# Joined: the recurrence's block tiles made half a pair earlier, and the differential attention as one row of 32 units

**Trace summary.** One profiled execution on the slowest core, in us unless ns is written; L12 is line 12 of the kernel. 1 busy time (PEld: TensorE's weight loads), 2 busy tenths in 40 slices (PEclk: granted clock), 3 DMA queues, 4 the chain that ended last, 5 costly groups with the idle time before them and its releaser, 6 DMA issues.

```text
span 4130.4 us, 44862 instructions
## 1 busy us (share of the span) xinstructions
PE 3833.3 (93%) x18324; PEld 3018.0 (73%) x18324; DVE 1994.5 (48%) x3392; ACT 1368.3 (33%) x2435; POOL 345.8 (8%) x355
## 2 busy tenths in 40 slices
PE   8999998799899999899889799999999999999999
PEld 6878787555686778787656577787877766667887
DVE  5353444333455443534323367556944556654432
ACT  4232332233324322323223333433233443443322
POOL 2111111000121111111100042000000000000000
PEclk9999999899999999999999899999999999999999
DMA  3111111111122111111111022543333322324443
GB/s 139 52 60 43 62 52 51 41 54 49 58 95 74 62 51 52 52 52 62 41 41 62 31 92 88 150 125 103 126 103 95 129 95 98 106 84 148 138 140 112
DMA packets 88301, 337.48 MB, mean 82 GB/s; under 512 B 25504, under 2 KB 25888, under 8 KB 55200
## 3 DMA queue, kind: packets, MB, share of 16 engines
q1 hardware_dynamic: 88096, 334.61, 24.4%
HBM read 303.12 MB, written 31.46 MB: 81 GB/s over the span
## 4 chain that ended last, share of the span: by engine, by line
PE 81%; DVE 13%; ACT 4%; issue 1%; DMA 1%; SPq 0%; DVEq 0%; ACTq 0%
PE bank L150 79%; DVE qrs L175 2%; DVE weights_lo L158 2%; PE bank L153 2%; DVE mix L158 1%; ACT weights_hi L191 1%; ACT L191 1%; DVE mix L175 1%; DVE t L175 1%; DVE c_powers L158 1%; DVE carried L166 0%; ACT mix L191 0%; DMA ld_bc<-in_bc 0%; ACT qrs L191 0%; DVE qrs L163 0%
## 5 line engine op out<-in xcount | busy, mean ns | idle before, releaser
L150 PE MATMUL bank<-xhi,weights_hi 128*128 128x512 f32 x3072 | 1299.4, 423 | 94.5 <-DVE weights_lo L158 48.8
L150 PE MATMUL bank<-xhi,weights_lo 128*128 128x512 f32 x3072 | 1214.8, 395 | 0.0
L150 PE MATMUL bank<-xlo,weights_hi 128*128 128x512 f32 x3072 | 1211.8, 394 | 0.0
L158 DVE TENSOR_TENSOR weights_lo<-weights,weights_hi 128x512 fp32r<-128x512 f32 x976 | 687.9, 710 | 1072.1 <-ACT weights_hi L191 1068.9
L191 ACT ACTIVATE weights_hi<-weights 128x512 fp32r<-128x512 f32 x976 | 607.2, 627 | 1146.3 <-PE bank L150 1143.5
L150 PEld LDWEIGHTS bank<-xhi,weights_hi 128*128 128x128 f32 x3072 | 587.9, 191 | 241.9 <-issue 77.2
L150 PEld LDWEIGHTS bank<-xhi,weights_lo 128*128 128x128 f32 x3072 | 584.2, 190 | 130.7
L150 PEld LDWEIGHTS bank<-xlo,weights_hi 128*128 128x128 f32 x3072 | 587.9, 191 | 105.7 <-issue 10.0
L150 PEld LDWEIGHTS bank<-mix 128*128 128x128 f32 x1792 | 232.9, 192 | 45.1 <-ACT mix L191 18.1
L150 PE MATMUL bank<-mix 128*128 128x128 f32 x1792 | 238.2, 276 | 21.5 <-ACT mix L191 13.5
L158 DVE TENSOR_TENSOR mix<-mix,bank 128x512 f32<-128x512 f32 x232 | 158.6, 685 | 153.2 <-PE bank L150 151.9
(11 more groups left out here) (378 smaller groups left out, 4289.1 us busy)
## 6 DMA issues: line engine op xcount, KB each, us to landing
weights<-in_wide SPq DMA_DIRECT2D x244, 1024.0 KB, 4.9
small_w<-in_narrow SPq DMA_DIRECT2D x10, 1024.0 KB, 4.9
spill<-cos SPq DMA_DIRECT2D x36, 256.0 KB, 2.0
spill<-sin SPq DMA_DIRECT2D x36, 256.0 KB, 2.0
head<-spill SPq DMA_DIRECT2D x32, 256.0 KB, 3.6
gate<-spill SPq DMA_DIRECT2D x32, 256.0 KB, 2.6
x_scratch<-mix SPq DMA_DIRECT2D x16, 256.0 KB, 5.7
ld_bc<-in_bc SPq DMA_DIRECT2D x16, 256.0 KB, 3.0
```

Source lines behind the costliest of these rows:

```text
L150: return Nothing() if self.e is None else self.e.matmul(o, lhsT, rhs, start=start, stop=stop)
L158: return Nothing() if self.e is None else self.e.tensor_tensor(o, a, b, op)
```

**Old kernel.**

- time, median of 3 runs (lowest, highest): 4132.14 us (4131.44, 4135.24)
- the profiled execution: time, span: 4132.07 us, 4130.4 us
- mean granted TensorE clock: 0.971 of full speed
- busy: PE, DVE, ACT, POOL: 3833.3, 1994.5, 1368.3, 345.8 us
- chain that ended last, share of the span: PE 81%, DVE 13%, ACT 4%, others 2%

**Task.**

```python
    def step(state, inp):
        r_t, w_t, k_t, v_t, a_t, b_t = inp
        sa = jnp.einsum('bhvk,bhk->bhv', state, a_t)
        state = (state * w_t[:, :, None, :] + sa[..., None] * b_t[:, :, None, :]
                 + v_t[..., None] * k_t[:, :, None, :])
        return state, jnp.einsum('bhvk,bhk->bhv', state, r_t)
```

```python
        s = jnp.einsum('bqhcd,bkhcd->bhcqk', q_blk, k).astype(jnp.float32) * scale
        s = jnp.where(causal, s, -jnp.inf)
        p = jax.nn.softmax(s, axis=-1)
        w = p[:, :, 0] - lam * p[:, :, 1]
        return jnp.einsum('bhqk,bkhe->bqhe', w.astype(v.dtype), v)
    ...
        attn = rms_norm(attn, subln_gain[l]) * (1.0 - lam_init)
        y_att = attn.reshape(bsz, seq, D_ATT) * jax.nn.silu(z_att)
```

**Modification.**

**The block tiles.** `blocks_vector`, `blocks_scalar` and `blocks_gpsimd` take the block tiles out of the head of each half. Those of half 0 are made in the prelude. Those of half 1 are made in half 0, on DVE right behind GT, on ACT behind the copy of U, on POOL behind the levels, each with a wait for the last reader of the tiles on PE (RK, vtok). In the prelude the subtraction cum_before moves from behind DVE's reciprocal to right behind the scan, ACT makes the three exponentials and a_scaled in one go, ka moves up behind kk, and the steps of the previous pair's norm and the weaves are spread differently; there are 17 half grains as before. PE's own order in the recurrence is the same.

```diff
         def rwkv_takes_vector(V, l, j, half):
             u = l, j, half
             m3 = [P, HC, P]
             meet_before(V, *u)
-            for h in range(2):
-                r = halves(h)
...
-                V.stt(abd[r, :, 64 * h:64 * h + 64], flat(kk), -1.0, flat(rw_prev), MUL, MUL).then_inc(*VR.step("a", *u, h))
-                V.wait_ge(VR.after("ka", l, j))
-                V.tt(bbd[r, :, 64 * h:64 * h + 64], flat(t1), flat(rw_inv), MUL).then_inc(*VR.step("b", *u, h))
...
             V.tt(GT, bank("G", C), rch[:, half * HC:half * HC + HC, :], ADD).then_inc(*VR.step("G", *u))
+            if half == 0:
+                blocks_vector(V, l, j, 1)
...
+        def blocks_vector(V, l, j, half):
+
+            u = l, j, half
+            if half:
+                V.wait_ge(PR.after("RK", l, j, 0))
...
                 V.scan(cum, reset.rearrange("p a b -> p (a b)"), t2, MUL, ADD).then_inc(*VR.step("cum", l, j))
+                V.wait_ge(VR.last())
+                V.tt(rw_prev, cum, t2, SUB).then_inc(*VR.step("cum_before", l, j))
                 weave(V, 2)
                 V.wait_ge(SR.after("k_root", l, j))
                 V.recip(t1, t1).then_inc(*VR.step())
                 V.wait_ge(VR.last())
                 V.tt(kk, kk, t1, MUL).then_inc(*VR.step("kk", l, j))
-                V.wait_ge(VR.last())
-                V.tt(t1, cum, t2, SUB).then_inc(*VR.step("cum_before", l, j))
                 weave(V, 2)
```

```diff
-            weave(T, 12)
-            for h in range(A_H):
...
+        UNITS = [(h, i) for h in range(A_H) for i in range(QT)]
...
+            weave(T, 4)
+            head_tensor(T, 0)
+            weave(T, 8)
+            for u, (h, i) in enumerate(UNITS):
+                q_t, k_t = sets[h % 4][1:3]
+                n_s = P * (i + 1)
+                for c in range(2):
...
+                if i == 2:
+                    if h:
+                        output_vector(V, h - 1)
+                    if h + 1 < A_H:
+                        head_vector(V, h + 1)
...
+            n, k_t = h % 2, sets[h % 4][2]
+            V.wait_ge(SR.after("root", "q", h))
+            V.recip(q_root[n], q_root[n]).then_inc(*VR.step())
...
+            V.wait_ge(SR.after("root", "k", h))
+            V.recip(krs, krs).then_inc(*VR.step())
+            V.wait_ge(VR.last())
+            V.wait_ge(VR.after("gains"))
+            V.stt(k_t, k_t, gain[:, 1:2], krs, MUL, MUL).then_inc(*VR.step("k_normed", h))
```

More of the change, by code:

```diff
@@ L992, in rwkv_gpsimd, with blocks_gpsimd @@
             meet(Q, "rwkv", l)
+        def blocks_gpsimd(Q, l, j, half):
+            if half:
+                Q.wait_ge(PR.after("RK", l, j, 0))
+            for h in range(2):
+                r = halves(h)
+                flat = slice(C * HC * half, C * HC * (half + 1))
+                Q.wait_ge(VR.after("k", l, j))
+                Q.wait_ge(GR.last())
+                Q.tt(kbd[r, :, 64 * h:64 * h + 64], kx[r, flat].rearrange("p (a b) -> p a b", b=C),
+                     rw_inv[r, flat].rearrange("p (a b) -> p a b", b=C), MUL).then_inc(*GR.step("kb", l, j, half, h))
         def norm_others(U, l, j):
@@ L1377, in rwkv_scalar, with blocks_scalar @@
             meet(E, "rwkv", l)
+        def blocks_scalar(E, l, j, half):
+            if half:
+                E.wait_ge(PR.after("vtok", l, j, 0))
+            for h in range(2):
+                r = halves(h)
+                E.wait_ge(GR.after("blocks_zero", l))
+                E.wait_ge(VR.after("mixed", l, j))
+                E.act(vbd[r, :, 64 * h:64 * h + 64], vv[r, C * HC * half:C * HC * (half + 1)].rearrange("p (a b) -> p a b", b=C),
+                      ACT.Copy).then_inc(*SR.step("v", l, j, half, h))
         def rwkv_takes_scalar(E, l, j, half):
@@ L1381, in rwkv_takes_scalar @@
             meet_before(E, *u)
[L1382 to L1386, removed]
             def bank(name, *more):
@@ L2185, in diff_others @@
             weave(U, 12)
-            for h in range(A_H):
[L2187 to L2194, removed]
+            for h, i in UNITS:
+                weave(U, 6)
+                if i == QT - 1:
+                    diff_until(U, h + 3)
+                    if head is not None and h + 3 < A_H:
+                        head(h + 3)
+            weave(U, 8)
         def diff_sync(Y):
@@ L2200, in head @@
             def head(h):
[L2201 to L2205, removed]
+                diff_until(Y, h)
+                if h > 3:
+                    Y.wait_ge(VR.after("y_att", h - 4))
                 for n, name in enumerate(("v", "q", "k", "z")):
-                    reload(Y, (name, h), sets[h % 2][n], HEADS[h % 2], h)
@@ new lines, in output_tensor @@
+        def output_tensor(T, h):
+            b, freed = side.take(VR, "y_att", h)
+            T.wait_ge(freed)
+            T.wait_ge(VR.after("o_normed", h))
+            for i in range(QT):
+                t = T.tr(b[:, P * i:P * i + P], osb[h % 2][:, P * i:P * i + P], ident)
+            t.then_inc(*PR.step("o_turned", h))
+        def diff_scalar(E):
+            for h in range(3):
+                diff_until(E, h)
+            squares_scalar(E, 0)
+            weave(E, 4)
+            head_scalar(E, 0)
+            weave(E, 4)
@@ L2312, in diff_scalar @@
[L2312 to L2322 removed]
+                if u > 1:
+                    output_scalar(E, u - 2)
@@ L2328, in diff_vector @@
-            weave(V, 12)
+            for h in range(3):
+                diff_until(V, h)
+            weave(V, 4)
             V.wait_ge(LAMBDAS.after("lam"))
```

385 lines of the change are left out of this document (228 added, 157 removed).

**Forecast.** PE was taken as the bound: its work, idle waits and half-clock losses. From 4132.07 us, −21.0 − 6.8 (half 1) − 4 (half 0) − 41 (differential attention) = −73 gave 4059 us; 8-in-10 range 4044 to 4090.

**After the run.** New time over old: 0.9867, so faster.

The changed kernel takes 4079.14 us (median; 4077.49 to 4082.87) beside 4133.69 us for the kernel before on the same chips: ratio 0.9867, 95% interval 0.9852 to 0.9882. It is faster by 55 us, where 73 were forecast; 4079 lies inside the range given (4044 to 4090), but 20 us above the forecast of 4059. The profiled execution took 4077.65 us, its span is 4075.9 us, 54.5 us less than the 4130.4 of before.

A forecast was written before the change was run, and what follows sets the result against it.

The forecast's parts named there:

- (b): Differential attention: thin transposes and two-column squares lower the clock, one drop a head giving 4073 us, two 4086; chance 0.12.
- (c): Differential attention gains only in part: k's reciprocal makes a split late in each head, 4089 us, or half, 4074; chance 0.17.
- (e): Half 1: the blocks' wait is replaced by one for atok's or LT's bank, attention as forecast, 4087 us; chance 0.05.
- Half 1: Eight boundaries between recurrence halves: PE's wait for bbd goes, −21.0 us, and half clock behind four of them, −6.8 us.
- Differential attention: Head waits, their half clock, small split waits, the uncovered end and some PE work go: −41 us in sum.
- I cost it at nothing: Differential attention's start: twelve head loads ahead of the next weight fetch cost nothing, or one wait of 2 to 4 us.
- Half 0: Preludes and first halves, both layers: 14.6 us gained, 10.2 lost to half clock, net −4 us, bounds +5 and −15.
- LT can come earlier by 1.4 us: Second pair: LT gains 1.15 us plus some DVE idle time; all four pairs 7.3 us a layer, 14.6 for both.
- 1.7 us at half clock behind it: Behind the new wait at LT, about 5 us in three of four pairs, half clock costs 6 × 1.7 = 10.2 us.
- The bound of +5: Preludes and first halves: slower end if DVE's order makes a split late, a third of 3.35 us in five of eight pairs.
- (d): Differential attention: PE waits for the chain in each of 32 units, 138 us less the 73, 4197 us; chance 0.04.
- (a): Preludes: the waits and half clock go entirely as the bonus product ends 1 to 2 us sooner, 4046 us; chance 0.13.

**Why the prediction was right, and where it was not.**

That 4079 lies inside the range is in part luck. The forecast's own spread ended at 4068, and the part of the range above it was there for the rivals (b), (c) and (e), none of which came. What filled it is the half 0 of the forecast itself, and the clock.

**Half 1**: right in mechanism and in size, -28.0 for -27.8, wait and half clock each where they were read.

**Differential attention**: right, -39.8 for -41. The step that failed is the small one, "I cost it at nothing": the first head's loads do come late, 2.4 us, and the 8 us behind that wait run at a clock of 0.60. I had looked at the fetch behind the loads, and not at the transposes of v that stand four half grains behind their issue where twelve stood before. That this place is the cause is read from the order of the program; no kernel was run with the transposes later.

**Half 0**: the sign was wrong, +10 for -4, and this is most of the 18 us that are missing. The frame of the step was right: LT waits for the bank of the bonus product, 5.78 to 6.38 us in three of four pairs where about 5 were expected, and the waits for splits came back there. Two terms failed:
- "LT can come earlier by 1.4 us", and 14.6 us in all. In the second pair it came earlier by nothing, and in the four pairs of the first layer, counted from the k norm's matmul, by 0.1, 0.05, 1.4 and 0.6 us where 1.1, 1.4, 2.6 and 2.2 were forecast; both layers make 5.7 us. I measured DVE's chain from the start of its reciprocal (19.8 us, 18.5 after) and took that start as given. It is 15.6 us behind the k norm's matmul now, where it was 13.2: in front of it stands a split, and its weights_hi stands behind the three exponentials that ACT now makes in one go. And the blocks, moved to beside POOL's rr and kbd, cost 3.7 us in place of 1.7. Each was removed by an edit that brought LT forward (k's reciprocal first, 1.5 and 2.8 us in two of three pairs; POOL behind, 2.1 us).
- "1.7 us at half clock behind it". It was 1.5 to 3.0 us a pair, and the six stretches from LT to the end of half 0 became 11.9 us longer in place of 10.2: I took the price from waits of 2.0 and 2.6 us, and this wait is 5.8 us. With the bonus product moved, three of the six pairs have no half clock there.

The rest of the +10 are some 3 us in the preludes ahead of the k norm's matmul, where the waits are the same before and after and only the clock differs.

The bound of +5 was too narrow, and it didn't follow from its own basis either: a third of 3.35 us in five pairs is 5.6 us, and -4 + 5.6 is +1.6. Nor does the spread of 4050 to 4068 follow from the bounds that it names, which make 4046 to 4072. And the chance of 0.03 for no measurable change belongs to no rival: (d) holds 0.04 and is spent on slower.

**Code that was not changed** got 3.5 us slower, by the clock alone: PE's waits in it are 0.6 us shorter than before. No term allowed for that.

**The rivals**: (a) did not come, though the kernel that moves the bonus product shows that its premise was to be had with one edit. (b) is refuted: clock 1.00 over 395 us with 7 of the 8 groups of two-column matmuls in it. The Trainium skill, page "TensorE: Matmul & The Clock Gate", section "Part 4: PE-mode transpose", says that transposes don't count as busy work in the way matmuls do; in this stretch, with transposes in every unit, nothing of it shows in the clock. (c), (d) and (e) did not come: no unit waits, and half 1 has no new wait.

**What to carry to other kernels.**

When a wait's cause is removed, ask which instruction releases the next resource and where it stands in its engine's queue; here a bank of PSUM, held until DVE reached a product that stood behind unrelated work, took back all that the removed waits for splits had given, and moving that one product ahead of the unrelated work gave 36 us with no work saved. Read a chain from a point that the change doesn't move, not from a start that it may delay, and look at what runs beside an instruction in its new place. Price half clock behind a wait as a range that includes nothing, and take a part that moves the time by a few us to be shown only when its own wait, and not only the clock, moved in the trace. A sum of nothing can hide a gain in one place and a loss in another: compare pair by pair.

**What the runs showed of the hardware.**

**DVE and POOL at once.** In the change the 16 instructions abd of half 0 take 1.51 us (the first of a pair) or 0.84 (the second), and the 16 of half 1, made while POOL is idle, 0.40 to 0.42. With POOL kept behind them in three of four pairs, those of these pairs take 0.41 and 0.42 too. This agrees with the Trainium skill, page "SBUF — State Buffer", section "Who interferes with whom": a DVE instruction with two inputs in SBUF and a POOL instruction that reads SBUF lock each other out. The one at 268.82 took 1.51 us beside POOL's rr, in place of 0.41.

**The clock behind nearly the same wait is not the same.** The stretch from the second layer's last wait for kpe to the first of the state space branch has the same code in all kernels. PE's waits in it sum to 62.8 us before and 62.2 after, and over all kernels to between 62.2 and 64.3. Two kernels (start to end us, busy PE, PEld, DVE, ACT, POOL, PEclk), before and after:

```profile
2068.39:3002.13 933.74, 870.95 (x3706) 653.71 (x3706) 530.89 (x1108) 312.46 (x548) 71.14 (x57) 0.97 0.29 92
```

```profile
2050.49:2987.71 937.22, 875.01 (x3707) 656.27 (x3707) 530.97 (x1108) 312.34 (x548) 71.11 (x57) 0.96 0.29 91
```

Over twelve kernels it is 933.4 to 934.2 us in eight and 937.2 to 937.4 in four, with nothing between, and the four have no longer waits than the eight (62.2 to 62.4 us): the spells of half clock behind these waits fall in one of two patterns. The differential attention has such a spread too: with 32 units, 553.8 to 559.5 us over eleven kernels. A part of it can be placed: behind the first head's wait of 1.7 to 2.6 us the granted clock over the next 8 us is 1.00 in three of these kernels and 0.57 to 0.60 in eight, and the longest of the waits is among the three. What chooses the pattern was not found. The gain of an edit worth under 5 us can't be told from such a change of pattern by the whole time of this kernel, however small its interval.
